# Reversing transposes by a flip matrix on TensorE instead of a backward read on ScalarE

## The edit

The two backward reads of ScalarE become forward reads. The transposes in front of them (48 of the pairs, 16 of the queries' prompt tiles) become plain matmuls against a constant with ones on the anti-diagonal, which transpose and reverse in one. The constant takes the place of 128 columns of zeros in the same block of constants. A turned query tile is then copied by one instruction of 320 columns instead of two of 256 and 64.

```diff
-for _n, _w in (("ident", 128), ("gx", 16), ("slots", 128), ...
+for _n, _w in (("ident", 128), ("gx", 16), ("flip", 128), ...
...
@@ turn(n), TensorE
-                    last = tr(ps[:, 3 + n % 2, t * P:(t + 1) * P], src, ident)
+                    if kind in (1, 3) and t < 2:
+                        last = mm(ps[:, 3 + n % 2, t * P:(t + 1) * P], src, c("flip"), start=True, stop=True)
+                    else:
+                        last = tr(ps[:, 3 + n % 2, t * P:(t + 1) * P], src, ident)
...
@@ pair_turn(p), TensorE
-                        last = tr(ps[:, 3 + k, a:a + 128], sc_p[k][:, a:a + 128], ident)
+                        last = mm(ps[:, 3 + k, a:a + 128], sc_p[k][:, a:a + 128], c("flip"), start=True, stop=True)
...
@@ ScalarE
-            def backward(bank, n):
-
-                (step, rows), (one, _) = bank.ap
-                return bass.AP(tensor=bank.tensor, offset=bank.offset + P - 1, ap=[[step, rows], [P, n], [-one, P]])
-
...
@@ turned(n), ScalarE
-                bank = ps[:, 3 + n % 2]
-                if kind in (1, 3):
-                    copy(dst[:, 0:NPROMPT].rearrange("p (t q) -> p t q", q=P), backward(bank, 2))
-                    copy(dst[:, NPROMPT:NT], bank[:, NPROMPT:NT]).then_inc(tr_used, 1)
-                else:
-                    copy(dst, bank[:, 0:NMEM if kind == 0 else NT]).then_inc(tr_used, 1)
+                copy(dst, ps[:, 3 + n % 2, 0:NMEM if kind == 0 else NT]).then_inc(tr_used, 1)
...
@@ head_turned(h), ScalarE
+                w = 384 if h < H else 512
                 act.wait_ge(pt_mm, h + 1)
-                out = sc_p[place(h)[0]]
-                if h < H:
-                    copy(out[:, 0:384].rearrange("p (t q) -> p t q", q=P), backward(ps[:, 3 + h % 2], 3)).then_inc(pt_ready, 1)
-                else:
-                    copy(out, ps[:, 4, :]).then_inc(pt_ready, 1)
+                copy(sc_p[place(h)[0]][:, 0:w], ps[:, 3 + h % 2 if h < H else 4, 0:w]).then_inc(pt_ready, 1)
...
+    c["flip"][:] = np.eye(P)[::-1]
```

More of the change, by code:

```diff
@@ L96 @@
 _at = 0
-for _n, _w in (("ident", 128), ("gx", 16), ("slots", 128), ("ones", 128), ("ltri", 128), ("iota", 64),
+for _n, _w in (("ident", 128), ("gx", 16), ("flip", 128), ("ones", 128), ("ltri", 128), ("iota", 64),
                ("gmix", 16), ("gmem", 16), ("bs", 4), ("bss", 4), ("gff", 16), ("wr", KT * 36), ("wst", 4 * 128), ("wsbd", 4 * 64),
@@ L261, in hybrid_step @@
         assert done + 9 * P + 1024 <= NCST
-        pm = field(cst, CST["slots"][0], 3, P)
+        pm = field(cst, CST["flip"][0], 3, P)
         actT = field(stat, 184, 2, SLOTS)
```

## What the kernel has to compute

```python
def dilated_attend_prompt(q, k, v, rel_bias):
    ...
    for window, dil in DILATIONS:          # (128, 1), (512, 4), (2048, 16)
        ...
        sc = jnp.einsum("brnqhe,brnkhe->brnhqk", qs, kk) * scale + bias
        sc = jnp.where(valid[None, None, :, None], sc, -jnp.inf)
        m = jnp.max(sc, axis=-1, keepdims=True)
        p = jnp.exp(sc - m)
        l = jnp.sum(p, axis=-1, keepdims=True)
        o = jnp.einsum("brnhqk,brnkhe->brnqhe", p / l, vv)
        ...
    return combine_by_denominator(outs, lses).astype(dtype)
```

## Where the time went without the edit

| | |
|---|---|
| median of 3 runs | 1116.12 us (1114.86 to 1120.78) |
| profiled execution, its own time | 1116.12 us |
| span of the profile | 1114.3 us |
| granted TensorE clock, mean | 0.99 |
| TensorE matmul busy | 1028.9 us (92%) |
| VectorE busy | 546.3 us (49%) |
| ScalarE busy | 201.6 us (18%) |
| chain that ended last | PE 70%, DMA 17%, DVE 8%, ACT 2% |

### One profiled run, no edit

The page is one execution under the profiler, slowest core; times in us unless marked ns, Lnnn a source line. Parts: engine busy times, 40 slices in busy tenths (PEclk is TensorE's granted clock), DMA queues, the critical chain, the costliest instruction groups (busy, mean ns, idle before and its releaser), DMA issues.

```text
span 1114.3 us, 17292 instructions
## 1 busy us (share of the span) xinstructions
PE 1028.9 (92%) x7161; PEld 579.7 (52%) x7161; DVE 546.3 (49%) x1076; ACT 201.6 (18%) x471; POOL 43.5 (4%) x40
## 2 busy tenths in 40 slices
PE   8999999999999999999999989998997968798887
PEld 3687776666666666677777443333332323232232
DVE  3776554664565465585542045545443434344432
ACT  1022112221212231312010112121211111111012
POOL 0030110001100000010000000000000000000000
PEclk9999999999999999999999999999999999999999
DMA  9989549999999999734855378999999999999996
GB/s 314 356 267 322 223 137 409 351 373 360 343 422 411 403 372 365 285 112 165 326 225 228 151 300 374 416 428 428 426 428 426 428 427 429 428 429 427 427 427 231
DMA packets 38980, 384.53 MB, mean 345 GB/s; under 512 B 4911, under 2 KB 7599, under 8 KB 10895
## 3 DMA queue, kind: packets, MB, share of 16 engines
q1 hardware_dynamic: 36336, 375.83, 83.7%
q0 software_dynamic: 1568, 5.62, 1.9%
q10 hardware_dynamic: 1008, 2.10, 0.6%
HBM read 375.63 MB, written 7.90 MB: 344 GB/s over the span
## 4 chain that ended last, share of the span: by engine, by line
PE 70%; DMA 17%; DVE 8%; ACT 2%; issue 2%; POOL 1%; SPq 0%; ACTq 0%; DVEq 0%; POOLq 0%
PE ps L620 24%; DMA arena<-w_gu 13%; PE ps L612 7%; PE ps L1089 7%; PE ps L1016 5%; PE ps L1127 4%; DMA arena<-w_proj 4%; PE ps L1108 4%; PE ps L810 4%; PE ps L602 3%; PE ps L777 3%; DVE cst L1910 1%; DVE cst L1843 1%; PE ps L1132 1%; PE ps L793 1%
## 5 line engine op out<-in xcount | busy, mean ns | idle before, releaser
L620 PE MATMUL ps<-arena 128*128 128x256 f32 x1456 | 331.4, 382 | 0.4 <-DVE arena L1445 0.4
L620 PEld LDWEIGHTS ps<-arena 128*128 128x128 f32 x1456 | 270.5, 190 | 48.9 <-issue 13.2
L1089 PE MATMUL ps<-arena,cst 128*32 128x512 f32 x1024 | 124.5, 621 | 32.3 <-DMA arena<-w_gu 30.6
L1910 DVE STREAM_TRANSPOSE cst<-ps 128x512 f32<-128x512 f32 x31 | 22.2, 716 | 176.1 <-PE ps L1016 176.1
L612 PE MATMUL ps<-arena 128*64 128x256 f32 x832 | 101.3, 385 | 0.0
L1089 PEld LDWEIGHTS ps<-arena,cst 128*32 128x32 f32 x1024 | 32.0, 112 | 116.3 <-issue 79.1
L1016 PE MATMUL ps<-arena,cst 128*32 128x512 f32 x768 | 91.0, 607 | 0.0
L1108 PE MATMUL ps<-arena,stat 128*32 128x512 f32 x512 | 61.6, 598 | 23.3 <-DVE stat L1914 23.2
L612 PEld LDWEIGHTS ps<-arena 128*64 128x64 f32 x832 | 55.1, 136 | 38.6 <-issue 15.9
L1940 DVE COPY arena<-ps 32x512 f32<-32x512 f32 x62 | 42.9, 691 | 38.7 <-PE ps L1108 37.4
L1418 DVE TENSOR_TENSOR arena<-arena 128x512 f32<-128x512 f32 x52 | 35.7, 686 | 51.1 <-PE ps L620 43.6
(11 more groups left out here) (287 smaller groups left out, 956.6 us busy)
## 6 DMA issues: line engine op xcount, KB each, us to landing
arena<-w_gu SPq DMA_DIRECT2D x64, 2048.0 KB, 29.8
arena<-w_dn SPq DMA_DIRECT2D x32, 2048.0 KB, 28.0
arena<-w_proj SPq DMA_DIRECT2D x43, 1024.0 KB, 8.1
arena<-kc SPq DMA_DIRECT2D x16, 2048.0 KB, 10.7
arena<-vc SPq DMA_DIRECT2D x16, 2048.0 KB, 10.3
arena<-w_o SPq DMA_DIRECT2D x16, 1024.0 KB, 4.9
arena<-kc SPq DMA_DIRECT2D x8, 1024.0 KB, 8.8
arena<-vc SPq DMA_DIRECT2D x8, 1024.0 KB, 11.1
```

Source lines behind the costliest of these rows:

```text
L620: last = mm(psum[:, regions(v)[j - 1]], left[a], right[:, a], start=first and opens and a == 0, stop=final and a == 1, skip_group_check=True)
L1089: last = mm(ps[g:g + 32, 0, :], xgT[:, s % 2, kt, :], w[:, k, :], start=kt < 4, stop=kt >= KT - 4)
```

## A guess before measuring

The prediction took in-order TensorE as the bottleneck where the change acts: +0.8 us at most from longer first loads, 0 us from ScalarE's removed copies, some hidden in waits, giving 1116.6 us, range 1113.5 to 1121.0.

## Measured

New time over old: 1.0056, so slower.

The changed kernel takes 1122.24 us (median of 14 runs, 1120.71 to 1124.02) against 1115.71 us before (14 runs, 1113.51 to 1120.78). The ratio is 1.0056, 95% interval 1.0045 to 1.0067: slower by 6.5 us, outside the predicted range and on the side given a chance of 0.09. In all, 38 executions of the changed kernel were timed: 37 took 1119.65 to 1128.33 us, and one, at a granted clock of 0.65, took 1542.49 us and is compared with nothing.

The account below looks back on a forecast made before the run.

Parts of the forecast that it names:

- the side given a chance of 0.09: Whole kernel: slower by over 0.5%, chance 0.09; within 0.5% had 0.87, faster by over 0.5% had 0.04.
- a flip matmul comes every 0.11 us, like a transpose: TensorE, 64 changed instructions: with loads and columns overlapped, each flip matmul takes the 0.11 us spacing of a transpose.
- first-load term: TensorE, 16 groups (8 pairs, 8 turns of queries): one longer first load of 0.05 us each, +0.8 us.
- The rival named in the prediction: TensorE: f32 matmul load and columns do not overlap, 64 x 0.10 = 6.4 us, about 1123 us; slower side 0.09.
- TensorE bounds this stage: Where the change acts: input projection units keep in-order TensorE the bottleneck, so only its time for 64 changed instructions counts.
- the waits in which the prediction let a part hide: Where the change acts: some of the added +0.8 us at most would hide in waits; no size given.
- ScalarE's part: ScalarE copies: backward read looks free (384 columns 483 ns, 320 forward 428); eight vanished 64-column copies of 232 ns give 0 us.

## Review

### Why the prediction was wrong

**The main cause.** The change made 64 f32 transposes of 128x128 tiles into f32 matmuls. Each such matmul runs as two TensorE instruction pairs (a weight load and a pass of the columns), each transpose as one. Before, a pair's six transposes were 6 loads and 6 passes in 0.65 us of TensorE's queue; after, its six matmuls are 12 and 12 in 1.34 us, with 0.11 us from one pass to the next in both. That is +0.11 us for each of 64 operations, 7.0 us in all, on an engine that runs its queue in order and in the stage of the change is busy for 376.6 of 381.4 us. The kernel went from 1115.71 to 1122.24 us, +6.5, ratio 1.0056 (1.0045 to 1.0067). With the flip matrix and the forward copies kept and only the 64 matmuls put back to transposes, it took 1116.25 us, against 1115.74 of the kernel before beside it, ratio 1.0009 (0.9990 to 1.0029). With the 64 matmuls alone in the kernel before, its backward copies kept, it took 1121.75 us, ratio 1.0052 (1.0030 to 1.0074). Between two marks that enclose 56 of the operations, both kernels with the matmuls take 388.1 us and both without them 381.4 and 381.5.

**The step that failed.** The prediction said that "a flip matmul comes every 0.11 us, like a transpose", and so charged only one longer first load per group, 0.8 us in all. It had read 0.11 us correctly from four loads in 0.52 us at the small true matmul of the trace before. But those four loads are two matmuls: the source writes two of them per sample unit, 16 in all, and the trace has 32 instructions of that line, as this row of the trace before says.

```profile
L817 PE MATMUL ps<-cst,arena x32: 192/276/297, 197.7 to 452.9; 128*128 128x32 f32 x32
```

The transposes of the pairs are 48 in the source (8 pairs of six) and 48 in the trace before. The price was taken per instruction and multiplied with source operations. The term of the sum should have been 64 x 0.11 = 7.0 us, instead of 0.8. By that the time would have been about 1123 us. The first-load term itself was about right in size but not in place: a turn that stands behind other transposes paid none of it (+0.69 us for six matmuls), one that does not paid about 0.05 us (+0.74). Over the stage both kinds of turn together came to 0.12 us per matmul.

**The rival named in the prediction.** For a slower end the prediction named loads and columns that do not overlap, at 0.10 us per matmul: 6.4 us, about 1123 us. That number is close to what was measured, but by luck, as the mechanism is another. They do overlap. The load lasts 192 ns and the pass 275, and the next pass starts 0.11 us after the last. What is paid is a second load and pass. A range that ended at 1121.0 left this case out, although its own rival reached it.

**What held.** TensorE bounds this stage, and time added to its queue arrives at the end: of 7.0 us of added passes 6.5 arrived, with an interval of 5.0 to 7.5 that holds them all, so the waits in which the prediction let a part hide are not seen to have hidden any; the rest of the program behind the stage took 553.8 us against 554.2. With 88 more transposes made matmuls the kernel took 1134.76 us, 12.5 us over the changed one, so there was no slack to hide even that. ScalarE's part was also read rightly: with the transposes a copy of 384 columns took 483 ns backward and forward, with the matmuls 478 both ways, and leaving out eight copies of 64 columns moved nothing that can be measured (the 1116.25 us above contain both).

**The rule, and the price by passes.** The Trainium skill, Perfetto Trace Analysis, section Transposes, asks that transposes be done as transposes and not as standard matmuls; by that rule the trace agrees, with 0.11 us against about 0.22 per 128x128 tile. The Trainium skill, FP8 and Floating Point Precision, section TensorE Precision Notes, states that true FP32 takes 4 passes through the array. Taking one column per cycle at the clock's upper level of 2.4 GHz, an estimate from it is 4 x 128 / 2.4 = 213 ns for such a matmul. The trace, at a granted clock of 1.00, has two instructions 0.11 us apart, which is 0.22 us, so it agrees in the time while it shows two records and not four.

**What stays open.** With a 128x128 load, passes of 32 and of 128 columns both come 0.11 us apart, and those of 256 columns 0.21 to 0.22 us. At 32 columns something other than the columns sets the distance. At 128 columns, half of the 256-column distance is 0.11 us as well, so the columns and whatever holds the 32-column passes would give the same, and the traces cannot tell which it is; no run varied the load with the columns fixed.

### What to carry to other kernels

Before a transpose is exchanged for a matmul in f32, count the instructions of a true f32 matmul in the trace against the calls in the source, and price the operation by the time from one operation to the next, not from one record to the next. Here a matmul cost two records and twice the queue time, while the transposing form took a permutation matrix in the place of the identity and gave the reversed tile at the old price. Moving an access pattern off an engine with slack (ScalarE, 18% busy) onto the one that bounds the stage had nothing to win here, as the pattern cost nothing where it was.

### What the runs showed of the hardware

A TensorE transpose with the flip matrix as its constant reversed the tile in transit, at 0.69 us for six loads, the same as with the identity. A backward PSUM read of 384 f32 columns on ScalarE cost what a forward one does: 483 ns both ways with the transposes in front, 478 both ways with the matmuls. A group of three f32 matmuls that ended in a 64-column tile (stationary operand 128x64) held TensorE for 0.21 us per operation more than its transposes, where groups of full tiles paid 0.11 to 0.13. The surplus sits at the 64-column tile, whose two passes held the queue for 0.37 us where its transpose held it for 0.11; the cause of that is open.
